# Where the high parts of w_out are kept in a one-layer encoder step with 32 experts

### What does this kernel compute?

```python
def token_mixer(x, s_ret, s_conv, pos, chunked, w_in, beta_ret, beta_conv, conv_w, conv_b, w_out):
    proj = jnp.einsum('bld,de->ble', x, w_in)                   # 1024 -> 3584
    q, k, v, g, bg, cg, hc = jnp.split(proj, ...)
    ...                                                         # rotary, retention, group norm, silu(g)
    u = cg * hc                                                 # short convolution over u, 3 taps
    ...
    conv_out = bg * z * beta_conv
    y = jnp.einsum('ble,ed->bld', jnp.concatenate([ret_out, conv_out], axis=-1), w_out)   # 1024 x 1024
    return y, s_ret_new, s_conv_new

def encoder_layer(...):
    m, s_ret_new, s_conv_new = token_mixer(...)
    h = layer_norm(DEEPNORM_ALPHA * x + m, ln1_g, ln1_b)
    f = moe(h, w_router, b_router, w_gu, b_gu, w_down, b_down)  # w_gu: 32 x 1024 x 2048, w_down: 32 x 1024 x 1024
    return layer_norm(DEEPNORM_ALPHA * h + f, ln2_g, ln2_b), s_ret_new, s_conv_new
```

### What was edited?

The high parts of w_out's first column half go to `lnp` (chunks 0 to 3) and room 6 (chunks 4 to 7), those of the second half to rooms 0 and 1. Rooms 2 to 5 and 7 are called for expert pieces as the convolution's pieces leave them; room 6 is called when `piece_used` is 16, room 0 at 17 and room 1 at 18. The splits of chunks 4 to 7 and of the second half, and the load of the first norm's tables into `lnp`, move to later places on ScalarE and VectorE.

```diff
@@ -62,7 +62,7 @@
 IN_PIECES = 2 * len(IN_COLS)
 PARTS = 2
 OUT_PIECES = 4
-HIGH_ROOMS = ((2, 3), (4, 5))
+HIGH_ROOMS = ((None, 6), (0, 1))
 MIX_PIECES = IN_PIECES + OUT_PIECES
 GU_PIECES, DN_PIECES = 8, 4
 PAIR_PIECES = 2 * (GU_PIECES + DN_PIECES)
@@ -148,6 +148,8 @@
             x_lo = sb("x_lo", [128, KC, T], F32R, early)
         xy = sb("xy", [128, NT, D])
         hid = sb("hid", [128, NT, D])
+        with ExitStack() as early:
+            lnp_hi = sb("lnp_hi", [128, 4, 512], F32R, early)
         lnp = sb("lnp", [128, 2, D])
         cst = sb("cst", [128, C_W])
         biasp = sb("biasp", [3 * E, 3 * D], BF16)
@@ -330,7 +332,8 @@
 
         def out_hi(n, c):
 
-            return out_parts[:, HIGH_ROOMS[n][c // 4], (c % 4) * 512:(c % 4 + 1) * 512]
+            r = HIGH_ROOMS[n][c // 4]
+            return lnp_hi[:, c, :] if r is None else out_parts[:, r, (c % 4) * 512:(c % 4 + 1) * 512]
 
         def out_lo(n, c):
             r, o = out_words(n, c)
@@ -535,14 +538,11 @@
 
                 expert_piece(j, 0, 1, side[j]).then_inc(side_full[j], 16)
 
-            high_rooms = HIGH_ROOMS[0] + HIGH_ROOMS[1]
+            late_rooms = HIGH_ROOMS[0][1:] + HIGH_ROOMS[1]
             for n in range(PARTS, free):
-                if n not in high_rooms:
+                if n not in late_rooms:
                     sp.wait_ge(piece_used, MIX_PIECES - RING + n + 1)
                     first_room(n)
-            sp.wait_ge(piece_used, IN_PIECES)
-            for n in range(PARTS):
-                first_room(n)
             sp.wait_ge(o_t_out, H)
             first_side(LATE[0])
             sp.wait_ge(conv_ready, CT)
@@ -550,19 +550,21 @@
             sp.wait_ge(rets_stored[0], 16)
             first_room(RING + 1)
             sp.wait_ge(piece_used, IN_PIECES + 2)
-            for n in HIGH_ROOMS[0] + (free, free + 1):
+            for n in HIGH_ROOMS[0][1:] + (free, free + 1):
                 first_room(n)
             sp.wait_ge(rets_stored[1], 16)
             sp.wait_ge(rets_stored[2], 16)
             first_room(RING + 2)
+            sp.wait_ge(piece_used, IN_PIECES + 3)
+            first_room(HIGH_ROOMS[1][0])
+            first_room(free + 2)
             sp.wait_ge(rets_stored[3], 16)
             sp.wait_ge(retp_stored, 16)
             first_room(RING + 3)
             first_side(LATE[1])
-            for k in range(2):
-                sp.wait_ge(piece_used, IN_PIECES + 3 + k)
-                first_room(HIGH_ROOMS[1][k])
-                first_room(free + 2 + k)
+            sp.wait_ge(piece_used, MIX_PIECES)
+            first_room(HIGH_ROOMS[1][1])
+            first_room(free + 3)
             sp.wait_ge(h_raw, 2 * NT)
             first_side(LATE[3])
             sp.wait_ge(logit_mm, NT)
@@ -745,6 +747,8 @@
             def out_high(c):
 
                 pe.wait_ge(mixed_hi_ready, c + 1)
+                pe.wait_ge(out_hi_ready, c + 1)
+                pe.wait_ge(out_lo_ready[0], c + 1)
                 for t in range(NT):
                     if c == 0:
                         pe.wait_ge(o_t_out, t + 1)
@@ -768,6 +772,8 @@
                 for c in chunks:
                     x_h, x_l = mixed_hi[:, c, t * 128:(t + 1) * 128], mixed_lo[:, c, t * 128:(t + 1) * 128]
                     out = bank[mix_banks[t][1]][:, :]
+                    if t == 0:
+                        pe.wait_ge(out_hi_ready, KC + c + 1)
                     pe.matmul(out, x_h, out_hi(1, c), start=(c == 0), stop=False)
                     if t == 0:
                         pe.wait_ge(out_lo_ready[1], c + 1)
@@ -834,8 +840,6 @@
                         pe.matmul(bank[2 * a + n][64 * hf:64 * hf + 64, :], sel[:, a, :],
                                   biasp[:, n * FF + hf * 512:n * FF + (hf + 1) * 512], start=True, stop=False)
 
-            pe.wait_ge(out_hi_ready, KC)
-            pe.wait_ge(out_lo_ready[0], KC)
             for c in range(H):
                 out_high(c)
             pe.wait_ge(conv_ready, CT)
@@ -851,7 +855,6 @@
             streams(3)
             for c in range(H, KC):
                 out_low(c)
-            pe.wait_ge(out_hi_ready, 2 * KC)
             wout(0, range(4))
             pe.wait_ge(sts_out, H)
             for t in range(1, NT):
@@ -1173,16 +1176,9 @@
                     act.copy(out_hi(n, c), room(r)[:, o]).then_inc(out_hi_ready, 1)
 
             high_parts(21)
-            act.wait_ge(piece_used, 10)
+            act.wait_ge(score_out, H)
             out_high_parts(0, range(4))
-            high_parts(22)
-            out_high_parts(0, range(4, KC))
-            high_parts(23, 24, 25)
-            act.wait_ge(piece_used, 12)
-            out_high_parts(1, range(KC))
-            act.wait_ge(score_out, H)
-            for n in range(2):
-                act.dma_start(lnp[:, n, :], ln1[n:n + 1, :].to_broadcast([128, D])).then_inc(ln1_in, 16)
+            high_parts(22, 23, 24, 25)
             act.wait_ge(stp_mm, 1)
             act.wait_ge(qk_t_out, 6)
             act.copy(kk[:, 0, :], bank[7][:, :]).then_inc(stp_out, 1)
@@ -1197,6 +1193,8 @@
                 act.activation(z[:, c, :], u[:, c, 0:ZW], ACT.Identity, scale=chn[:, c, 0:1], bias=chn[:, c, 3:4])\
                     .then_inc(tap_ready, 1)
             high_parts(26, 27)
+            act.wait_ge(piece_used, IN_PIECES - 1)
+            out_high_parts(0, range(4, KC))
             act.wait_ge(piece_used, IN_PIECES)
             act.dma_start(xy[:, :, :], x_tok.rearrange("(t p) n -> p t n", p=128)).then_inc(x_in, 16)
             act.wait_ge(chan_in, 48)
@@ -1209,6 +1207,7 @@
             for c in range(CT):
                 act.wait_ge(conv_ready, c + 1)
                 act.copy(mixed_hi[:, H + c, :], qkt[:, H + c, :]).then_inc(mixed_hi_ready, 1)
+            out_high_parts(1, range(KC))
 
             def store_states(h):
                 act.wait_ge(sts_out, h + 1)
@@ -1220,6 +1219,9 @@
 
             store_states(2)
             store_states(3)
+            act.wait_ge(piece_used, IN_PIECES + 2)
+            for n in range(2):
+                act.dma_start(lnp[:, n, :], ln1[n:n + 1, :].to_broadcast([128, D])).then_inc(ln1_in, 16)
             act_banks = ((0, 1), (7, 3), (2, 4))
 
             def copy_h_t(t, n):
@@ -1446,7 +1448,7 @@
                     dve.tensor_tensor(out_lo(n, c), room(r)[:, o], out_hi(n, c).bitcast(F32), ALU.subtract)\
                         .then_inc(out_lo_ready[n], 1)
 
-            out_low_parts(0, range(KC))
+            out_low_parts(0, range(4))
 
             dve.wait_ge(chan_in, 48)
             dve.wait_ge(bias_split, 1)
@@ -1570,6 +1572,7 @@
 
             def gain_and_offset():
 
+                dve.wait_ge(ln1_in, 32)
                 for n, op in enumerate((ALU.mult, ALU.add)):
                     for t in range(NT):
                         if n:
@@ -1624,17 +1627,16 @@
                 dve.tensor_copy(sel_down[:, :, :], sel_all[:, bass.ds(2 * n, 2)].unsqueeze(2)
                                 .to_broadcast([3 * E, 2, SLOTS])).then_inc(sel_down_ready, 1)
 
+            out_low_parts(0, range(4, KC))
+            new_states(0)
             mixed_low(*range(H))
-            new_states(0)
+            new_states(1)
             mixed_low(*range(H, KC))
-            new_states(1)
+            new_states(2)
             out_low_parts(1, range(3))
-            new_states(2)
-            out_low_parts(1, range(3, 6))
             new_states(3)
-            out_low_parts(1, range(6, KC))
+            out_low_parts(1, range(3, KC))
             dve.wait_ge(x_in, 16)
-            dve.wait_ge(ln1_in, 32)
             dve.wait_ge(router_in, 32)
             link(dve.memset(ones, 1.0))
             router_sums()
```

### What does the profiler show before the change?

The page is one execution under the profiler, slowest core; times in us unless marked ns, Lnnn a source line. Parts: engine busy times, 40 slices in busy tenths (PEclk is TensorE's granted clock), DMA queues, the critical chain, the costliest instruction groups (busy, mean ns, idle before and its releaser), DMA issues.

```text
span 1118.3 us, 13609 instructions
## 1 busy us (share of the span) xinstructions
PE 1076.1 (96%) x5558; PEld 543.7 (49%) x5558; DVE 332.7 (30%) x600; ACT 201.0 (18%) x348; POOL 91.0 (8%) x50
## 2 busy tenths in 40 slices
PE   9999999999999999999999989999998989898994
PEld 6889978353434343434443434343434343433431
DVE  3487984512121212121313120212131313121114
ACT  3244313120102020202010101020111111111101
POOL 4675500000000000000000000000000000000002
PEclk9999999999999999999999999999999999999998
DMA  9970299999999999999999999999999999999993
GB/s 352 328 233 1 87 384 379 427 426 425 425 430 427 426 429 425 428 428 428 427 429 430 426 429 430 427 427 430 428 427 430 430 427 428 430 427 428 427 428 151
DMA packets 55747, 436.27 MB, mean 390 GB/s; under 512 B 8032, under 2 KB 18016, under 8 KB 28992
## 3 DMA queue, kind: packets, MB, share of 16 engines
q1 hardware_dynamic: 49184, 428.68, 92.0%
q10 hardware_dynamic: 6528, 7.09, 1.8%
HBM read 431.78 MB, written 3.97 MB: 390 GB/s over the span
## 4 chain that ended last, share of the span: by engine, by line
PE 64%; DMA 27%; DVE 0%; ACT 0%; POOL 0%; issue 0%; DVEq 0%; SPq 0%; ACTq 0%; POOLq 0%
DMA ring<-w_down 24%; PE bank L997 24%; PE bank L1023 17%; PE bank L933 8%; PE bank L623 4%; DMA old_rooms<-w_down 3%; PE bank L1046 1%; PE bank L834 1%; PE bank L1048 1%; PE bank L978 1%; PE bank L1006 1%; PE bank L759 1%; PE bank L824 1%; PE bank L752 1%; PE bank L771 1%; PE bank L774 1%
## 5 line engine op out<-in xcount | busy, mean ns | idle before, releaser
L997 PE MATMUL bank<-ring,xg 128*64 128x512 f32 x1536 | 345.6, 595 | 8.5 <-DMA ring<-w_gu 8.5
L997 PEld LDWEIGHTS bank<-ring,xg 128*64 128x64 f32 x1536 | 105.0, 136 | 211.6 <-issue 186.6
L1023 PE MATMUL bank<-ring,act_t 128*64 128x512 f32 x672 | 150.7, 594 | 7.2 <-DMA ring<-w_down 7.2
L997 PE MATMUL bank<-old_rooms,xg 128*64 128x512 f32 x496 | 112.4, 595 | 5.0 <-DMA old_rooms<-w_gu 5.0
L1735 DVE SCALAR_TENSOR_TENSOR oo_lo<-oo_raw,gate_s,oo_hi 128x512 fp32r<-128x512 f32 x32 | 24.0, 752 | 310.0 <-ACT oo_hi L1262 310.0
L1763 DVE TENSOR_SCALAR gate_c<-bank 128x512 f32<-128x512 f32 x32 | 22.1, 692 | 258.1 <-PE bank L997 258.1
L933 PEld LDWEIGHTS bank<-onehot,hid 128*128 128x128 f32 x720 | 85.9, 196 | 12.2 <-issue 12.2
L1023 PEld LDWEIGHTS bank<-ring,act_t 128*64 128x64 f32 x672 | 46.3, 137 | 90.9 <-issue 77.9
L933 PE MATMUL bank<-onehot,hid 128*128 128x128 f32 x720 | 88.8, 283 | 0.0
L1749 DVE TENSOR_TENSOR xy<-xy,bank 128x512 f32<-128x512 f32 x84 | 52.7, 683 | 107.7 <-PE bank L1048 107.7
L1339 POOL TENSOR_TENSOR rstd<-veps,minus_half 128x1 f32<-128x1 f32 x6 | 3.3, 546 | 966.6 <-DVE veps L1525 966.6
(11 more groups left out here) (238 smaller groups left out, 943.2 us busy)
## 6 DMA issues: line engine op xcount, KB each, us to landing
ring<-w_gu SPq DMA_DIRECT2D x90, 2048.0 KB, 30.6
ring<-w_down SPq DMA_DIRECT2D x41, 2048.0 KB, 33.1
old_rooms<-w_gu SPq DMA_DIRECT2D x30, 2048.0 KB, 31.4
old_rooms<-w_down SPq DMA_DIRECT2D x13, 2048.0 KB, 33.0
ring<-w_in SPq DMA_DIRECT2D x13, 1024.0 KB, 14.4
ring<-w_gu SPq DMA_DIRECT2D x12, 1024.0 KB, 10.6
old_rooms<-w_down SPq DMA_DIRECT2D x6, 1024.0 KB, 16.0
over_q<-w_down SPq DMA_DIRECT2D x3, 2048.0 KB, 18.1
```

What stands on the lines that cost most here:

```text
L997: mm = pe.matmul(bank[2 * a + n][64 * hf:64 * hf + 64, :], xg[:, c, 64 * a:64 * a + 64], w[:, col:col + 512], start=False, stop=(c == KC - 1))
L1023: mm = pe.matmul(bank[b][64 * hf:64 * hf + 64, :], act_t[:, a, c % 4, 64 * (c // 4):64 * (c // 4) + 64], w[:, c % run, hf * 512:(hf + 1) * ...
```

### How fast was the old version?

| | before |
|---|---|
| time, median of 3 (lowest to highest) | 1121.43 us (1121.12 to 1121.55) |
| the profiled execution: its time / the span in its profile | 1120.33 us / 1118.3 us |
| TensorE matmul busy | 1076.1 us (96%) |
| VectorE / ScalarE / GpSimd busy | 332.7 / 201.0 / 91.0 us |
| read from HBM | 431.78 MB, 390 GB/s over the span |
| chain of waits | PE 64%, DMA 27% |
| granted clock | 0.995 |

### What did the forecast say?

The DMA was taken to bound the end: 9.8 us of transfer moved into its gap, some given back, a 5 us lead, 4 to 5 us after the dry queue, less half a microsecond: 4 us, so 1117.4 us, range 1114.8 to 1120.8 us.

### Faster or slower?

The kernel needs nearly the same time, 0.17% less.

The changed kernel takes 1119.26 us (median of 12 runs, 1118.12 to 1120.25) against 1121.07 us (12 runs, 1120.61 to 1121.55): 1.8 us less, a ratio of 0.9983 with a 95% interval of 0.9976 to 0.9991. Its profiled execution took 1119.74 us, with a span of 1117.9 us.

The account below looks back on a forecast made before the run.

Parts of the forecast that it names:

- The end belongs to the DMA: From some point on, the end is when the DMA queue never runs dry, plus the bytes left at 428 GB/s.
- Four rooms in the gap, and some given back: Rooms 2 to 5 called in the DMA's idle 84 to 98 us: 9.8 us of transfer, a lead of 5 us by about 199 us.
- The queue runs dry at 215 us, leaving 4 us: New queue dry from about 215 to 217 us, awaiting rooms from TensorE; old one had work until 222 us; 4 to 5 us left.
- Half a microsecond lost later: At a later call paced by TensorE, half a microsecond more of the lead goes, leaving 4 us.
- TensorE unharmed: Moved splits still end 1 us or more before the products reading them; TensorE starts the experts at 196 us as before.
- The way to 1124 us: Late splits or late rooms 0 and 1 hold TensorE up and starve the queue, 5 us; slower had chance 0.07.

### Why was the prediction right on the mechanism and twice the size of the gain?

The main cause of the outcome: the end is set by the moment from which the DMA queue never runs low, and the expert pieces read during the convolution bring it forward, but only as far as TensorE frees rooms early enough for the next calls. With rooms 2 to 5 called after the convolution and all else of the change kept, the kernel takes 1123.28 us; called during it, 1119.26 us; with only two of the four called during it, 1119.29 us; the kernel before takes 1121.07 us.

**The end belongs to the DMA: right.** The prediction read from a full DMA at 428 GB/s and a pausing TensorE after 560 us that a lead of the DMA passes to the end. In the kernel with two early rooms a lead of 1.4 us at 204 us is one of 1.3 us at the last landing, 890 us later, and the measured gain is 1.8 us.

**Four rooms in the gap, and some given back: right, but the way there had two stretches that it did not name.** The prediction took 9.8 us of transfer out of the stretch behind the gap and expected the DMA to be ahead by 5 us at about 200 us, as rooms 6, 0 and 1 and the norm tables come later. The trace shows 4.2 us (the pieces called at 188 us are in by 201.4 instead of 205.6 us; the forecast was 199 and 204). The changed kernel, from 84 us on:

```profile
84.00:112.00 28.00, 28.00 (x166) 27.79 (x165) 13.62 (x16) 10.01 (x14) 15.86 (x7) 1.00 0.32 113
112.00:140.00 28.00, 28.00 (x230) 26.68 (x229) 25.82 (x61) 8.78 (x13) 15.96 (x11) 1.00 0.15 49
...
154.00:161.00 7.00, 7.00 (x40) 4.78 (x40) 5.88 (x9) 0.00 (x0) 0.00 (x0) 1.00 0.94 290
161.00:168.00 7.00, 7.00 (x31) 5.62 (x31) 6.86 (x12) 0.00 (x0) 0.00 (x0) 1.00 1.01 298
...
175.00:182.00 7.00, 7.00 (x48) 6.18 (x48) 4.82 (x16) 2.15 (x4) 1.65 (x3) 1.00 1.02 425
```

The kernel before:

```profile
154.00:161.00 7.00, 7.00 (x41) 4.92 (x40) 5.82 (x9) 0.00 (x0) 0.00 (x0) 1.00 1.07 373
161.00:168.00 7.00, 7.00 (x32) 5.62 (x31) 5.35 (x10) 0.00 (x0) 0.00 (x0) 1.00 1.05 378
...
175.00:182.00 7.00, 7.00 (x50) 6.23 (x49) 4.72 (x14) 2.15 (x4) 1.52 (x3) 1.00 0.67 244
```

In us of transfer at 428 GB/s, from the throughput of both kernels, the changed one is 4.8 ahead at 140 us, as the kernel before too had read one piece and the norm tables by then. It loses 3.5 until 175 us, most of it from 154 to 168 us, where it has little left to transfer, and gains 3.0 from 175 to 182 us, where the kernel before has little left.

That low stretch of the kernel before comes from a store. The sync engine waits for the fourth store of the states before its next calls. This store, called at 159.8 us with pieces queued beside it, landed at 179.8 us, and the calls went on then. In the changed kernel it is called at 160.0 us, when the piece before has just landed and the next is not yet called, and lands at 164.0 us. The Trainium skill, in "DMA: Bandwidth & Descriptors", section "Queues, rings and completion order", says that each DMA engine takes turns between the queues it has work for; by that rule a store beside a full load queue gets only its turns, and these two landings agree. The change also puts two calls, at 170.1 us, ahead of the wait for that store. In the kernel with two early rooms the store lands late (183.2 us) and the DMA still moves 428 GB/s from 175 to 182 us. Up to 140 us that kernel had moved as much as the kernel before, so its lead of 1.4 us comes from behind the gap: 3.0 us gained from 175 to 182 us, and 1.4 lost from 182 to 189 us (336 GB/s against 419), where its own calls wait for that store. With all four rooms called late the kernel is 4.8 us behind at 140 us and gets 2.7 back from 175 to 182 us. So the new order of the calls has a share beside the early reading; no run changes it alone, and how large it is stays open.

**The queue runs dry at 215 us, leaving 4 us: this is the term that was mis-sized.** The prediction let the queue work on without a break until about 215 us and charged two microseconds of latency there. It overlooked the calls in between, although their pace was in the same list of calls: all pieces called up to 188 us are in by 201.4 us, and the ones behind them can only be called when TensorE has freed their rooms, at 198.1, 199.8 and 203.2 us. Each of these calls comes 3.3 to 4.1 us before the piece ahead of it has landed, and from 196 to 210 us the DMA moves 380 and 384 GB/s instead of the 419 and 433 GB/s of the kernel before. The 2 MB of the third of these land 6.5 us after the piece before (206.96 to 213.42 us) instead of 4.9. The lead falls from 4.2 to 2.1 us within 12 us, so the run at 215 us had nothing more to lose. The measured gain is 1.8 us, the forecast was 4.

That this comes from late calls and not from contention, two pairs of measurements show. With half of the early rooms the same calls, at the same times, come 5.9 to 6.8 us before the pieces ahead have landed; the DMA then moves 426 and 432 GB/s from 196 to 210 us beside the same work of the engines, and the time is the same as with all four. And 2 us of extra matmuls just ahead of the experts cost the changed kernel 2.0 us, the kernel before 0.15 us: only the changed one has a queue that waits for TensorE there (its calls slip with it, and the DMA moves 284 GB/s from 196 to 203 us, against 426 in the kernel before with the same matmuls). What the change leaves is thus a kernel whose end follows both the DMA and the start of the experts.

**Half a microsecond lost later: too little in the profiled execution.** There the lead fell again, by the landings from 2.3 to 0.8 us at the run called at 271.4 us. The bytes show more than half of that loss earlier, from 252 to 259 us (384 GB/s against 433), and the rest from 273 to 280 us (389 against 417); in both places a call came only 3.3 us before the piece ahead had landed. The calls of the kernel before were 1.7 us earlier at that place. The granted clock explains the 1.7 us: 0.76 on average from 231 to 238 us (0.24 of 7 us is 1.7 us), with TensorE busy all the time before and in it, and the calls slip from 0.2 us late (233.03 against 232.84 us) to 1.7 us late (238.03 against 236.33 us) across it. In the kernel with two early rooms, whose profiled execution had no such dip, nothing is lost there. That such dips also make the changed kernel's times scatter more (2.1 us between the lowest and the highest, against 0.9 us before) fits, but was not tested.

**TensorE unharmed: right.** The prediction expected the later splits to end before the products that read them, and rooms 0 and 1 to be filled in time. The first call for a freed room comes at 198.1 instead of 197.9 us, and no wait of TensorE for a split of w_out or for the first pieces appears in the trace. The way to 1124 us that it named did not come about.

### What carries over to other kernels?

When the DMA sets the end, reading ahead in its idle time is worth what it can be ahead at the first place where it must wait for room, not the bytes moved; walk the calls one by one behind that place, with the landing of the piece before, and cap the gain there. A lead spent to that cap changes what else matters: delays of the compute engine that the old queue absorbed are then paid in full. Before moving buffers for such a lead, find the smallest amount that reaches the cap; here two rooms did what four did, within the intervals of about 1 us.

### What did the runs show of the hardware?

- A queue that is nearly empty costs more than its empty time. In the changed kernel the engines' busy share is 1.03 and 1.00 from 196 to 210 us while they move 380 and 384 GB/s. The call at 203.24 us came 3.7 us before the piece ahead of it had landed (1.9 us before the first of that piece's sixteen increments), and a lone piece of 1 MB, called at 85.09 us on an idle DMA, lands at 89.80 us: 4.7 us, of which 2.45 are its transfer at 428 GB/s, so by this estimate some 2.3 us are latency. The Trainium skill ("DMA: Bandwidth & Descriptors", section "Latency and other measured facts") speaks of a fixed cost of about 2 us per DMA, which agrees. Even so, 1.6 us were lost behind that call; where exactly stays open.
- A piece has landed when the last of its sixteen increments has come. The first and the last of them lie 1.6 us apart at 205 us and 4.7 us apart at 1097 us in the kernel before, 2.1 and 5.5 us in the changed one. Of the changed kernel's lead in its profiled execution, 1.1 us is left at the first increment of the last piece and 0.4 us at the last increment, which is the one that the chain waits for:

```profile
1063.91 32.92 DMA old_rooms<-w_down
...
1096.88 3.68 PE bank L1026 x16
```

- The granted clock fell to its lower level, 1.2 GHz, for 3.4 us in the profiled executions of four of the six kernels, from 233 us on in two and from 235.5 us on in the two with 2 us of matmuls added, with TensorE busy in the 7 us before it, and in two of them (the kernel before and the one with two early rooms) not at all in that place.
